# Samples' recurrent outputs and state updates, laid out anew on TensorE

## The chip, the cores and the metric

The kernel runs on one core of one Trainium2 chip. The metric is the device time of one execution in microseconds (us). Before the change the median of three runs was 1439.48 us (1436.84 to 1440.99). The engines are called as the profile calls them: PE is TensorE (PEld its weight loads), DVE VectorE, ACT ScalarE, POOL GpSimd, SP SyncE, which issues the DMAs.

## The reference, cut to what matters

One layer of a decoder: a mixer of two groups of heads (attention, and a recurrence called HGRN2), then a gated MLP. It is computed for a prompt of 1024 tokens and for 8 samples of 4 new tokens each. The change touches the recurrence of the samples alone. Each sample has a state S (128 x 128) for each of 4 heads:

```python
def hgrn_chunk(S, q, logf, kk, v):
    L = q.shape[2]
    b = jnp.cumsum(logf, axis=2)
    ...
    A = jnp.einsum('bhtk,bhsk,bhtsk->bhts', q, kk, dec)
    o = jnp.einsum('bhts,bhsv->bhtv', A, v) + jnp.einsum('bhtk,bhkv->bhtv', q * jnp.exp(b), S)
    b_last = b[:, :, -1:, :]
    S_new = jnp.exp(b_last[:, :, 0, :])[..., None] * S + jnp.einsum('bhsk,bhsv->bhkv', kk * jnp.exp(b_last - b), v)
    return S_new, o
```

For the samples the chunk is the 4 new tokens, so A is 4 x 4 for each sample; the kernel holds the eight of them in one block-diagonal matrix ATS. The two lines that matter are `o`, the samples' outputs, and the second term of `S_new`, the states' updates.

## The kernel before, in words

The trunk works through heads h = 0 to 3. For each head PE runs `attention(h)` and then `recurrence(h)`; in the latter the projections Q, K and V of head h + 1 are laid between the recurrence's small matmuls. A projection comes in three units (`unit`, L143 to L145) of 24 matmuls of 352 columns each. The last head has nothing to project; its `last_recurrence` is interleaved with the attention of the samples instead (`turn_keys`, `sample_scores`, `sample_values`). Each engine runs its instructions in the written order; what passes between engines goes through counting semaphores. A plain fp32 matmul of the program is two MATMULs in the trace, a transpose or a product of the split projections is one.

In each head the prompt's recurrence is built from levels 0 to 7. POOL takes differences of cumulated logs (`distances`, L589 to L597), ACT exponentiates them (`level`, L1225), DVE multiplies keys and queries in (`weigh`, L1535 to L1544), PE multiplies (`level`, L735 and L742), and DVE copies the products under a mask into AT (`level`, L1570, L1571). The products go through two PSUM banks, `rec[0]` and `rec[1]`, in a fixed order of uses: a use waits until the one before it in its bank has been read (`rec_free`). Levels 6 and 7 are uses 11 and 12, the samples' state updates 13 and 14, the squares of the attention's outputs 15 and 16.

The samples' steps of head h:
- `sample_levels`: ATS (32 x 32) is filled under masks by DVE (L1582). ATS is cleared once, at the start.
- `sample_outputs` on PE: one matmul with the values RI of the 32 sample tokens as weights and ATS streamed (L777), then for each of 8 samples its state SIN (128 x 128) as weights and its 4 decayed queries QD streamed (L779). The result is already turned as OR wants it: 128 partitions, 32 columns. ACT copies it to OR (L1294).
- `spread_keys` on DVE (L1589): the decayed keys KDT of the 32 tokens are multiplied by a row mask into KDM, eight copies, in each of which one sample's rows are left.
- `sample_updates` on PE: for each sample its KDM as weights and RI streamed (L788), four into each of the two banks. DVE adds them to the decayed states (L1613, eight operations).

The order of head h's recurrence, from the fifth level on: PE runs `level(h, 5)`, `sample_outputs(h)`, V unit 1, `sums(g, 1, 2)`, `level(h, 6)`, V unit 2, `level(h, 7)`, `sample_updates(h)`, `turn_half(h)` (L751), `attention_squares(h)` (L809), with g = h + 1. `sums` (L659) adds the squares of K over a head's columns into one of two banks, and waits until ACT has read the sum two before (`qk_ln`): for `sums(g, 1, 2)` that is `log(g, 1, 0)`. ACT runs `sample_outputs(h)`, the exponentials of levels 6 and 7, `log(g, 1, 0)` and `log(g, 1, 1)` (L1130, a logarithm), the eviction of V unit 1 (L1113), `log(g, 1, 2)` and `inverse(g, 1)` (L1135). DVE's `scale(g, 1, K)` (L1441) follows that, and then come levels 6 and 7, `sample_updates` and `half_turned`.

Of the kernel before, what the change touches and what calls it, by code (L numbers as in the profile page):

```python
# [22 lines left out]
P = 128  # L23
# [3 lines left out]
NB = 8  # L27
# [136 lines left out]

TA_ORDER = ["v0", "v2", "k1", "a0", "a1", "a2", "a3", "a4", "a5", "kd0", "a6", "a7", "kd2", "ri0", "ri2", "at"]
TB_ORDER = ["v1", "k0", "k2", "p0", "p1", "p2", "p3", "b4", "p4", "b5", "p5", "kd1", "b6", "p6", "b7", "p7", "ri1"]


# [83 lines left out]
def trunk(nc, io, keep, room, at):  # L254
# [6 lines left out]
    with ExitStack() as ctx:  # L261
# [20 lines left out]
        A, At = [part(21984, T), part(24032, T)], [part(23008, T), part(25056, T)]  # L282
        X = [part(19424 + j * TT, TT) for j in range(4)]
        AT = tiles(24032, NT)
        KDM = tiles(25056, NB)[0:NS]
        x = [part(X_AT[t], D) for t in range(NT + 1)]
        rb0 = part(RB_AT, TT)
        hf = part(HF_AT, TT).rearrange("p (s w) -> p s w", s=NPC)
# [55 lines left out]
        lt = sb("lt", [P, 2])  # L344
        rl = sb("rl", [P, 2])
        c1 = sb("c1", [P, 1])
        ATS = sb("ATS", [NS, NS])
        zp = [ps(f"z_ps{b}", [P, 512]) for b in range(2)]
        S = ps("S", [P, 2, T])
        TA = ps("TA", [P, 512])  # L350
# [63 lines left out]
        d_ready = sem("d_ready")  # L414
        ex_ready = sem("ex_ready")
        x_ready = sem("x_ready")
        at_clear = sem("at_clear")
        kdm_ready = sem("kdm_ready")
        rec_ready = [sem(f"rec_ready{p}") for p in range(2)]
        rec_free = [sem(f"rec_free{p}") for p in range(2)]  # L420
# [10 lines left out]
        with nc.Block() as block:  # L431
# [148 lines left out]
            @block.gpsimd  # L580
            def _(pool):
                tt = nc.gpsimd.tensor_tensor

                def distances(h, l):

                    n, w = level_tokens(l), 2 ** l // 2
                    bl, xl = blocks_of(B, 2 ** l, n), blocks_of(X[(l - 1) % 4], 2 ** l, n)
                    mid = bl[:, :, 0, w - 1:w].broadcast_to([P, n // (2 * w), w])
                    tt(xl[:, :, 0, :], mid, bl[:, :, 0, :], ALU.subtract)  # L589
                    if l > PAIRED:  # L590
                        tt(xl[:, :, 1, :], bl[:, :, 1, :], mid, ALU.subtract).then_inc(d_ready, 1)
                        return
                    if n > T:
                        rest = slice(T // (2 * w), n // (2 * w))
                        tt(xl[:, rest, 1, :], bl[:, rest, 1, :], mid[:, rest, :], ALU.subtract)
                    mids = B[:, 0:T].rearrange("p (e b s w) -> p e b s w", e=2, s=2, w=w)[:, :, :, 0, w - 1:w].broadcast_to([P, 2, HT // (2 * w), w])
                    tt(crossed(X[(l - 1) % 4], w), rights(B, w), mids, ALU.subtract).then_inc(d_ready, 1)  # L597

                def gated(h):
                    pool.wait_ge(gate_ready, h + 1)  # L600
                    tt(RG, RG, S2, ALU.mult).then_inc(rg_ready, 1)  # L601

                def attention(h):
                    gated(h)

                def recurrence(h):
                    pool.wait_ge(b_ready, h + 1)
                    pool.wait_ge(a_ready, (h + 1) * NT)
                    distances(h, 1)
                    distances(h, 2)  # L610
                    pool.wait_ge(ta_ready, ta_use(h, "a6"))
                    pool.wait_ge(tb_ready, tb_use(h, "b6"))
                    distances(h, 3)
                    pool.wait_ge(ta_ready, ta_use(h, "a7"))
                    pool.wait_ge(tb_ready, tb_use(h, "b7"))
                    nc.gpsimd.memset(AT, 0.0).then_inc(at_clear, 1)
                    pool.wait_ge(tb_ready, tb_use(h, "p6"))
                    distances(h, 4)
                    for l in (5, 6, 7):
                        u = L_USE[l - 4]  # L620
                        pool.wait_ge(rec_ready[u % 2], rec_use(h, u))
                        distances(h, l)

                for h in range(H):
                    attention(h)
                    if h == H - 1:
                        pool.wait_ge(z_ready, NPC * NCK)
                        nc.gpsimd.memset(QZ[:, :, :, :], 0.0).then_inc(qz_clear, 1)
                    recurrence(h)
                for d in range(2):  # L630
                    pool.wait_ge(mhi_ready, d + 1)
                    tt(m_lo[d][:, :, :], m_raw[:, d, :, :], m_hi[d][:, :, :].bitcast(F32), ALU.subtract).then_inc(mlo_ready, 1)

            @block.tensor
            def _(pe):
# [136 lines left out]
                def sample_outputs(h):  # L772
                    pe.wait_ge(states_in, 16 * h + 16)
                    pe.wait_ge(qd_ready, h + 1)
                    pe.wait_ge(rec_free[SG_USE % 2], rec_use(h, SG_USE))
                    bank = bank_free(h, SO_USE)
                    mm(bank[:, 0:NS], RI[0:NS, NT, :], ATS[:, :], start=True, stop=False)  # L777
                    for s in range(NB):
                        last = mm(bank[:, s * TS:(s + 1) * TS], SIN[:, s, :], QD[:, T + s * TS:T + (s + 1) * TS], start=False, stop=(s == NB - 1))  # L779
                    last.then_inc(rec_ready[SO_USE % 2], 1)  # L780

                def sample_updates(h):
                    pe.wait_ge(kdm_ready, h + 1)
                    for half in range(2):
                        u = SU_USE + half
                        bank = bank_free(h, u)
                        for j in range(4):
                            last = mm(bank[:, j * P:(j + 1) * P], KDM[:, 4 * half + j, :], RI[0:NS, NT, :], start=True, stop=True)  # L788
                        last.then_inc(rec_ready[u % 2], 1)

                def outputs(h):
                    pe.wait_ge(ta_free, ta_use(h, "at"))
# [137 lines left out]
                def recurrence(h):  # L930
# [26 lines left out]
                    level(h, 5)  # L957
                    sample_outputs(h)
                    unit(g, V_POS, 1)
                    sums(g, 1, 2)  # L960
                    level(h, 6)
                    unit(g, V_POS, 2)
# [5 lines left out]
                def last_recurrence(h):  # L968
# [26 lines left out]
                    turn_keys(7)  # L995
                    sample_outputs(h)
                    sample_scores(6)
                    level(h, 6)
                    turn_weights(0)
                    level(h, 7)  # L1000
# [92 lines left out]
            def _(act):  # L1093
# [86 lines left out]
                def output_square(h):  # L1180

                    dst = S1 if h + 1 < H else SQ3
                    act.wait_ge(rec_free[SO_USE % 2], rec_use(h, SO_USE))
                    a(dst[:, T:TT], OR[:, T:TT], ACT.Square).then_inc(sqo_ready, 1)
                    for half in range(2):
                        u = O_USE + half
                        act.wait_ge(rec_ready[u % 2], rec_use(h, u))
                        a(dst[:, 512 * half:512 * half + 512], rec[u % 2], ACT.Square).then_inc(sqo_ready, 1)
# [102 lines left out]

                def sample_outputs(h):
                    act.wait_ge(rec_ready[SO_USE % 2], rec_use(h, SO_USE))
                    a(OR[:, T:TT], rec[SO_USE % 2][:, 0:NS], ACT.Copy).then_inc(rec_free[SO_USE % 2], 1)  # L1294

                def recurrence(h):
                    g = h + 1
# [15 lines left out]
                    high(chunk_of(g, F_POS))  # L1313
                    sample_outputs(h)
                    level(h, 6), level(h, 7)
                    log(g, 1, 0), log(g, 1, 1)
                    evict(g, V_POS, 1, ZV).then_inc(z_free, 1)
                    log(g, 1, 2), inverse(g, 1)
# [3 lines left out]
                def last_recurrence(h):  # L1322
                    turned(h, 7), attended(h, 6)
                    keys(0), level(h, 1)
                    turned_rest(h, 7)
                    keys(1), level(h, 2)
                    attended(h, 7)
                    keys(2), level(h, 3)
                    keys(3), level(h, 4)
                    keys(4), keys(5), sample_exponentials(0), level(h, 5)  # L1330
                    keys(6), keys(7)
                    sample_outputs(h)
                    level(h, 6), level(h, 7)
                    sample_exponentials(1)
                    attention_square(h)
                    output_weights(0), output_weights(1)
                    attention_inverse(h)
                    output_square(h)
                    output_weights(2)
# [94 lines left out]
            def _(dve):  # L1434
# [143 lines left out]
                def sample_levels(h):  # L1578
                    bank = rec[SG_USE % 2]
                    dve.wait_ge(rec_ready[SG_USE % 2], rec_use(h, SG_USE))  # L1580
                    for l in range(SLEVELS):
                        last = v.copy_predicated(ATS[:, :], keep["slmask"][:, l, :], bank[0:NS, l * NS:(l + 1) * NS])  # L1582
                        if l < SLEVELS - 1:
                            link(last)
                    last.then_inc(rec_free[SG_USE % 2], 1)

                def spread_keys(h):
                    dve.wait_ge(tb_ready, tb_use(h, "p7"))
                    v.tensor_tensor(KDM, KDT[0:NS, NT:NT + 1, :].broadcast_to([NS, NB, P]),  # L1589
                                    keep["rowmask"][:, :].rearrange("p (b o) -> p b o", o=1).broadcast_to([NS, NB, P]), ALU.mult).then_inc(kdm_ready, 1)  # L1590

                def state_updates(h):
                    if h:
# [240 lines left out]

                v.memset(keep["eps"][:, :], EPS)
                v.memset(keep["ones"][:, :], 1.0)
                v.memset(ATS[:, :], 0.0)
                v.memset(selrow[:, :, :], 0.0)
                link(v.memset(rel[32:33, :], MASKED))
                for t in range(BATCH):  # L1840
# [1384 lines left out]
```

## Time and profile before

| | |
|---|---|
| runs before the change | 1439.48 us median of 3 (1436.84 to 1440.99) |
| profiled execution | 1441.33 us, of it the span from the first to the last instruction 1439.5 us |
| granted TensorE clock, mean over the span | 0.986 of full |
| PE / PEld busy | 1383.7 us (96%) / 1309.6 us (91%) |
| DVE / ACT / POOL busy | 1015.1 (71%) / 713.3 (50%) / 636.1 us (44%) |
| samples' outputs, L777 and L779 | 8 and 64 MATMULs, mean 282 and 254 ns |
| samples' updates, L788 | 64 MATMULs, mean 278 ns |

The page's first part gives busy time, share of the span and number of instructions of each engine. A MATMUL's duration in the trace runs from its start to its modelled end; matmuls overlap in the pipeline, so a group of sixteen of 0.25 us each can take 2 us, and the spacing of the starts is what a further one costs. The clock of PE is given as a share of full speed, and has two levels, 1.00 and 0.50. The head's recurrence with the samples' outputs stands at about 194, 333, 472 and 607 us.

### The profile page before, as it was taken

Reading aid. Unit: us, or ns where it says so; the run is one execution under the profiler, and the core shown is the slowest. Engines: PE = TensorE matmul, PEld = TensorE weight load, DVE = VectorE, ACT = ScalarE, POOL = GpSimd, SP = SyncE. Lnnn points to the kernel's source line nnn. Section 1 sums busy time; section 2 is a strip of 40 time slices with the busy share of each in tenths; the row PEclk is TensorE's granted clock in tenths of the full one; section 3 lists DMA queues with packets and bytes.
Section 4 is the critical chain, followed back from the end, with each engine's and each line's share of the span. In section 5 each row is a group of like instructions: output and inputs, shape, how many; then the busy total and the mean of one; then the engine's idle time right before and its main releaser. Section 6 shows DMA issues by size and latency. Waiting matters only on the chain.

```text
span 1439.5 us, 27690 instructions
## 1 busy us (share of the span) xinstructions
PE 1383.7 (96%) x10238; PEld 1309.6 (91%) x10238; DVE 1015.1 (71%) x1738; ACT 713.3 (50%) x1412; POOL 636.1 (44%) x416
## 2 busy tenths in 40 slices
PE   6999999999999998899989999999999999999998
PEld 5888999799889887669989999999999999999998
DVE  6448555855496557856598877778878777896952
ACT  6537554755564555354464444443444444444452
POOL 0000300030004002222149999999999975464840
PEclk9999999999999999999998999999999999999999
DMA  9221113110311032745411344334323448976862
GB/s 288 94 74 31 30 32 104 30 45 17 105 45 31 25 97 66 233 145 178 120 51 48 116 133 133 128 109 133 100 82 114 133 148 283 334 209 205 251 197 75
DMA packets 175126, 171.61 MB, mean 119 GB/s; under 512 B 9399, under 2 KB 145084, under 8 KB 175036
## 3 DMA queue, kind: packets, MB, share of 16 engines
q1 hardware_dynamic: 173790, 169.61, 37.4%
q8 instruction: 57, 0.93, 0.3%
q10 hardware_dynamic: 1246, 0.79, 0.2%
q14 instruction: 33, 0.27, 0.1%
HBM read 125.98 MB, written 44.39 MB: 118 GB/s over the span
## 4 chain that ended last, share of the span: by engine, by line
PE 47%; DVE 5%; DMA 2%; issue 1%; SPq 0%; ACT 0%; ACTq 0%; DVEq 0%
PE f_up L2389 8%; PE f_up L2391 8%; PE f_up L2390 8%; PE f_gp L2391 6%; PE f_gp L2389 6%; PE f_gp L2390 6%; DMA f_stage<-a_d 1%; PE f_dn L2389 1%; PE f_dn L2390 1%; PE f_dn L2391 1%; DMA f_ksum<-w_down 0%; DVE f_act L2991 0%; DMA a_d<-f_u 0%; DVE f_t2f L2870 0%; DVE f_t L2887 0%
## 5 line engine op out<-in xcount | busy, mean ns | idle before, releaser
L143 PE MATMUL z_ps<-h_hi,w_hi 128*128 128x352 f32 x600 | 203.0, 338 | 0.0
L145 PE MATMUL z_ps<-h_hi,w_lo 128*128 128x352 f32 x600 | 195.2, 325 | 0.0
L144 PE MATMUL z_ps<-h_lo,w_hi 128*128 128x352 f32 x600 | 194.8, 325 | 0.0
L2356 POOL TENSOR_TENSOR f_qlo<-f_raw,f_qhi 128x512 fp32r<-128x512 f32 x88 | 158.1, 1806 | 40.4 <-ACT f_qhi L2650 23.0
L2360 POOL TENSOR_TENSOR f_bring<-f_braw,f_bring 128x512 fp32r<-128x512 f32 x77 | 111.5, 1455 | 97.9 <-ACT f_bring L2681 97.7
L601 POOL TENSOR_TENSOR room<-room 128x1056 f32<-128x1056 f32 x4 | 9.7, 2436 | 311.7 <-ACT room L1269 311.7
L2356 POOL TENSOR_TENSOR f_qlo<-f_sum,f_qhi 128x512 fp32r<-128x512 f32 x66 | 120.9, 1845 | 13.0 <-ACT f_qhi L2650 13.0
L2991 DVE TENSOR_TENSOR f_act<-f_stage,f_act 128x264 fp32r<-128x264 f32 x132 | 94.7, 739 | 40.6 <-ACT f_act L2694 40.6
L143 PEld LDWEIGHTS z_ps<-h_hi,w_hi 128*128 128x128 f32 x600 | 114.7, 191 | 1.8 <-issue 1.3
L144 PEld LDWEIGHTS z_ps<-h_lo,w_hi 128*128 128x128 f32 x600 | 115.2, 192 | 0.3
L145 PEld LDWEIGHTS z_ps<-h_hi,w_lo 128*128 128x128 f32 x600 | 114.6, 191 | 0.0
L589 POOL TENSOR_TENSOR room<-room 128x512 f32<-128x512 f32 (+1 forms) x28 | 30.2, 1079 | 172.2 <-DVE room L1499 104.8
L2694 ACT ACTIVATE f_act<-f_stage 128x264 fp32r<-128x264 f32 x132 | 54.8, 421 | 97.2 <-PE f_gp L2391 36.1
L1113 ACT ACTIVATE room<-z_ps 128x352 f32<-128x352 f32 x81 | 37.2, 459 | 126.7 <-PE z_ps L145 117.7
L2650 ACT ACTIVATE f_qhi<-f_raw 128x512 fp32r<-128x512 f32 x88 | 54.8, 625 | 84.3 <-PE f_up L2391 44.3
L2389 PE MATMUL f_gp<-f_act,f_bring 128*128 128x264 f32 x231 | 66.2, 286 | 1.3 <-DVE f_act L2991 1.3
L2389 PE MATMUL f_up<-f_act,f_bring 128*128 128x264 f32 x231 | 65.7, 284 | 0.0
L2390 PE MATMUL f_gp<-f_act,f_bring 128*128 128x264 f32 x231 | 65.6, 284 | 0.0
L2391 PE MATMUL f_gp<-f_act,f_bring 128*128 128x264 f32 x231 | 65.6, 284 | 0.0
L2390 PE MATMUL f_up<-f_act,f_bring 128*128 128x264 f32 x231 | 65.5, 284 | 0.0
L2391 PE MATMUL f_up<-f_act,f_bring 128*128 128x264 f32 x231 | 65.4, 283 | 0.0
L2650 ACT ACTIVATE f_qhi<-f_sum 128x512 fp32r<-128x512 f32 x66 | 41.2, 627 | 38.3 <-PE f_up L2391 34.6
(470 smaller groups left out, 5007.0 us busy)
## 6 DMA issues: line engine op xcount, KB each, us to landing
f_stage<-a_d SPq DMA_DIRECT2D x132, 132.0 KB, 3.1
w_raw<-w_in SPq DMA_DIRECT2D x28, 512.0 KB, 3.9
a_d<-f_u SPq DMA_DIRECT2D x11, 1056.0 KB, 9.1
f_raw<-w_gate SPq DMA_DIRECT2D x22, 512.0 KB, 5.8
f_raw<-w_up SPq DMA_DIRECT2D x22, 512.0 KB, 5.0
f_braw<-w_down SPq DMA_DIRECT2D x44, 256.0 KB, 3.8
f_ksum<-w_down SPq DMA_DIRECT2D x33, 256.0 KB, 3.2
s_d<-f_ksum SPq DMA_DIRECT2D x11, 768.0 KB
```

The source lines that it names most:

```text
L143: nc.tensor.matmul(out, whi[:, k, :], hi[:, k, :], start=(k == 0), stop=False)
L144: nc.tensor.matmul(out, whi[:, k, :], lo[:, k, :], start=False, stop=False)
L145: last = nc.tensor.matmul(out, wlo[:, k, :], hi[:, k, :], start=False, stop=(k == chunks - 1))
L1113: return a(dst[:, piece(n)], bank_of(k)[:, 0:PW], ACT.Copy)
L2356: tt(qlo[i][:, :, :], source(b, i), qhi[i][:, :, :].bitcast(F32), ALU.subtract).then_inc(aw_ready, 1)
L2360: tt(ring[q % SLOTS][:, 1, :, :], braw[q % 8][:, :, :], ring[q % SLOTS][:, 0, :, :].bitcast(F32), ALU.subtract).then_inc(aw_ready, 1)
L2389: mm(out, wh, xh, start=first, stop=False, skip_group_check=goes_on)
L2390: mm(out, wh, xl, start=False, stop=False, skip_group_check=goes_on)
L2391: return mm(out, wl, xh, start=False, stop=last, skip_group_check=goes_on)
L2650: a(qhi[i][:, :, :], source(b, i), ACT.Copy).then_inc(ah_ready, 1)
L2694: a(acts[s % 8][:, 0, :], src, ACT.Copy).then_inc(th_ready, 1)
L2991: v.tensor_tensor(acts[s % 8][:, 1, :], src, acts[s % 8][:, 0, :].bitcast(F32), ALU.subtract).then_inc(tl_ready, 1)
```

## The change

In `sample_outputs` weights and stream change places. ATS becomes 32 x 256: each sample's four columns stand 32 apart (two halves of four samples), and the rest must be zero, so POOL clears it in every head. It is now the weights, and RI is streamed: two matmuls. Then each sample's 4 queries are the weights, put in one of four groups of 32 columns of the array (`tile_position`), and its state is streamed, 128 columns. The result has a token to a partition and must be turned: ACT copies it to OSM, PE transposes it in two halves (`turn_sample`, behind V unit 1), and ACT copies the needed columns to OR (`sample_turned`, behind level 7). In the last head `turn_sample` stands behind `sample_scores(6)`.

In the updates the values are masked instead of the keys: RIM holds four masked copies in rows 0 to 31 (samples 0 to 3) and four in rows 32 to 63 (samples 4 to 7), KD2 a second copy of the keys in rows 32 to 63. Each matmul streams the masked values of two samples, 256 columns, and both banks are waited for first.

```diff
-TA_ORDER = [..., "ri0", "ri2", "at"]
+TA_ORDER = [..., "ri0", "ri2", "so", "at"]
...
-        KDM = tiles(25056, NB)[0:NS]
+        RIM = room[0:2 * NS, 25056:25056 + 4 * P].rearrange("p (s c) -> p s c", c=P)
+        KD2 = room[NS:2 * NS, 25568:25568 + P]
...
-        ATS = sb("ATS", [NS, NS])
+        ATS = room[0:NS, 23648:23648 + 2 * P]
+        OSM = part(25696, 2 * P)
...
                     pool.wait_ge(tb_ready, tb_use(h, "p6"))
+                    nc.gpsimd.memset(ATS, 0.0).then_inc(ats_clear, 1)
                     distances(h, 4)
...
-                    mm(bank[:, 0:NS], RI[0:NS, NT, :], ATS[:, :], start=True, stop=False)
+                    for half in range(2):
+                        mm(bank[:, half * P:(half + 1) * P], ATS[:, half * P:(half + 1) * P], RI[0:NS, NT, :], start=(half == 0), stop=False, skip_group_check=True)
                     for s in range(NB):
-                        last = mm(bank[:, s * TS:(s + 1) * TS], SIN[:, s, :], QD[:, T + s * TS:T + (s + 1) * TS], start=False, stop=(s == NB - 1))
+                        half, row = s // 4, 32 * (s % 4)
+                        last = mm(bank[row:row + TS, half * P:(half + 1) * P], QD[:, T + s * TS:T + (s + 1) * TS], SIN[:, s, :], start=False, stop=(s >= 4),
+                                  tile_position=(0, row), skip_group_check=True)
                     last.then_inc(rec_ready[SO_USE % 2], 1)
+
+                def turn_sample(h):
+
+                    pe.wait_ge(rec_free[SO_USE % 2], rec_use(h, SO_USE))
+                    pe.wait_ge(ta_free, ta_use(h, "so") - 1)
+                    for half in range(2):
+                        last = nc.tensor.transpose(TA[:, half * P:(half + 1) * P], OSM[:, half * P:(half + 1) * P], ident[:, :])
+                    last.then_inc(ta_ready, 1)
 
                 def sample_updates(h):
                     pe.wait_ge(kdm_ready, h + 1)
-                    for half in range(2):
-                        u = SU_USE + half
-                        bank = bank_free(h, u)
-                        for j in range(4):
-                            last = mm(bank[:, j * P:(j + 1) * P], KDM[:, 4 * half + j, :], RI[0:NS, NT, :], start=True, stop=True)
-                        last.then_inc(rec_ready[u % 2], 1)
+                    banks = [bank_free(h, SU_USE + half) for half in range(2)]
+                    for j in range(0, 4, 2):
+                        for half in range(2):
+                            rows = slice(NS * half, NS * half + NS)
+                            last = mm(banks[half][:, j * P:(j + 2) * P], KD2 if half else KDT[0:NS, NT, :], RIM[rows, j:j + 2, :], start=True, stop=True)
+                            if j == 2:
+                                last.then_inc(rec_ready[(SU_USE + half) % 2], 1)
...
                     unit(g, V_POS, 1)
+                    turn_sample(h)
                     sums(g, 1, 2)
...
                     sample_scores(6)
+                    turn_sample(h)
                     level(h, 6)
...
                 def output_square(h):
...
-                    act.wait_ge(rec_free[SO_USE % 2], rec_use(h, SO_USE))
+                    act.wait_ge(ta_free, ta_use(h, "so"))
...
-                    a(OR[:, T:TT], rec[SO_USE % 2][:, 0:NS], ACT.Copy).then_inc(rec_free[SO_USE % 2], 1)
+                    a(OSM, rec[SO_USE % 2][:, 0:2 * P], ACT.Copy).then_inc(rec_free[SO_USE % 2], 1)
+
+                def sample_turned(h):
+                    act.wait_ge(ta_ready, ta_use(h, "so"))
+                    a(OR[:, T:TT].rearrange("p (s t) -> p s t", t=TS), TA[:, 0:2 * P].rearrange("p (s r) -> p s r", r=32)[:, :, 0:TS], ACT.Copy).then_inc(ta_free, 1)
...
                     level(h, 6), level(h, 7)
+                    sample_turned(h)
                     log(g, 1, 0), log(g, 1, 1)
...
                     level(h, 6), level(h, 7)
+                    sample_turned(h)
                     sample_exponentials(1)
...
                     dve.wait_ge(rec_ready[SG_USE % 2], rec_use(h, SG_USE))
+                    dve.wait_ge(ats_clear, h + 1)
...
                 def spread_keys(h):
                     dve.wait_ge(tb_ready, tb_use(h, "p7"))
-                    v.tensor_tensor(KDM, KDT[0:NS, NT:NT + 1, :].broadcast_to([NS, NB, P]),
-                                    keep["rowmask"][:, :].rearrange("p (b o) -> p b o", o=1).broadcast_to([NS, NB, P]), ALU.mult).then_inc(kdm_ready, 1)
+                    for half in range(2):
+                        mask = keep["rowmask"][:, 4 * half:4 * half + 4].rearrange("p (b o) -> p b o", o=1).broadcast_to([NS, 4, P])
+                        v.tensor_tensor(RIM[NS * half:NS * half + NS], RI[0:NS, NT:NT + 1, :].broadcast_to([NS, 4, P]), mask, ALU.mult)
+                    v.tensor_copy(KD2, KDT[0:NS, NT, :]).then_inc(kdm_ready, 1)
```

## Rows read from the trace of the kernel before

**Rows 1.** The page: busy time by engine; the chain that ended last, by engine.
```profile
PE 1383.7 (96%) x10238; PEld 1309.6 (91%) x10238; DVE 1015.1 (71%) x1738; ACT 713.3 (50%) x1412; POOL 636.1 (44%) x416
...
PE 47%; DVE 5%; DMA 2%; issue 1%; SPq 0%; ACT 0%; ACTq 0%; DVEq 0%
```
**Rows 2.** Timeline, head 2: start us, us, engine, line, operation, tiles, count [idle before].
```profile
471.75 0.40 PE L777 MATMUL S<-ATS,room 32*128 32x32 f32 x2
...
472.08 1.95 PE L779 MATMUL S<-room 128*128 128x4 f32 x16
...
474.06 0.20 ACT L1294 ACTIVATE room<-S 128x32 f32<-128x32 f32 x1 [2.88 <-PE S L779]
474.16 2.00 ACT L1225 ACTIVATE room<-room 128x1024 f32<-128x1024 f32 x2
...
476.18 1.28 ACT L1130 ACT_TABLE_LOAD   x1
...
477.47 1.00 ACT L1130 ACTIVATE room<-S,eps 128x352 f32<-128x352 f32 x2
...
478.17 0.83 PE L659 MATMUL S<-room,blk 128*128 128x352 f32 x2 [0.19 <-ACT room L1130]
```
**Rows 3.** Timeline, the same stretch of head 0: its first and last step.
```profile
193.85 0.40 PE L777 MATMUL S<-ATS,room 32*128 32x32 f32 x2
...
201.46 0.75 PE L659 MATMUL S<-room,blk 128*128 128x352 f32 x2
```
**Rows 4.** Windows, heads 0 and 2: us, busy by engine, granted clock, DMA.
```profile
197.00:198.00 1.00, 1.00 (x5) 1.00 (x4) 0.66 (x2) 1.00 (x2) 0.00 (x0) 0.50 0.00 0
...
474.00:478.00 4.00, 3.98 (x25) 3.69 (x24) 2.76 (x5) 3.90 (x6) 0.00 (x0) 1.00 0.00 0
```
**Rows 5.** Timeline, ACT at the start of head 1's attention.
```profile
221.10 0.47 ACT L1113 ACTIVATE room<-z_ps 128x352 f32<-128x352 f32 x1 [3.02 <-PE z_ps L145]
221.46 1.05 ACT L1105 ACTIVATE w_hi<-w_raw 128x1024 fp32r<-128x1024 f32 x1
222.52 1.28 ACT L1195 ACT_TABLE_LOAD   x1
```
**Rows 6.** Timeline, head 0 from its state updates to the squares.
```profile
207.59 2.09 PE L788 MATMUL S<-room 32*128 32x128 f32 x16
...
208.04 0.43 DVE L1571 COPY_PREDICATED room<-turnmask,S 128x256 f32<-128x256 int32 x1
208.85 2.16 DVE L1613 SCALAR_TENSOR_TENSOR room<-room,ends,S 128x128 f32<-128x128 f32 x8 [0.38 <-PE S L788]
209.61 0.66 PE L751 MATMUL TA<-ident,room 128*128 128x128 f32 x4
...
211.06 0.30 PEld L809 LDWEIGHTS S<-room,ones 128*128 128x128 f32 x2 [0.67 <-DVE room L1613]
```
**Rows 7.** Timeline, fp32 matmuls in parts of the array.
```profile
139.65 1.99 PE L690 MATMUL S<-room 64*128 64x512 f32 x8 [1.15 <-ACT room L1143]
...
202.14 0.49 PEld L742 LDWEIGHTS S<-room 128*32 128x32 f32 x32 [0.49 <-issue]
...
616.25 1.92 PE L862 MATMUL S<-s_V,s_PT 128*32 128x512 f32 x16
```
**Rows 8.** Timeline, the last head.
```profile
599.01 1.62 PEld L735 LDWEIGHTS S<-room 128*128 128x128 f32 x8 [1.23 <-DVE room L1544]
...
610.35 0.69 DVE L1535 TENSOR_TENSOR room<-room 128x512 f32<-128x512 f32 x1 [2.91 <-ACT room L1225]
...
619.84 2.15 DVE L1613 SCALAR_TENSOR_TENSOR room<-room,ends,S 128x128 f32<-128x128 f32 x8
...
622.05 0.30 PEld L809 LDWEIGHTS S<-room,ones 128*128 128x128 f32 x2 [0.67 <-DVE room L1613]
```
**Rows 9.** Line L1589: duration ns min/median/max, first and last start.
```profile
L1589 DVE TENSOR_TENSOR room<-room,rowmask x4: 1206/1499/1503, 180.6 to 591.9; 32x1024 f32<-32x1024 f32 x4
```
**Rows 10.** Timeline, POOL in head 0.
```profile
174.25 1.04 POOL L589 TENSOR_TENSOR room<-room 128x512 f32<-128x512 f32 x1 [9.39 <-PE S L735]
```

More of the change, by code:

```diff
@@ L163 @@
 PLACED = TOTAL_AT + TT
-TA_ORDER = ["v0", "v2", "k1", "a0", "a1", "a2", "a3", "a4", "a5", "kd0", "a6", "a7", "kd2", "ri0", "ri2", "at"]
+TA_ORDER = ["v0", "v2", "k1", "a0", "a1", "a2", "a3", "a4", "a5", "kd0", "a6", "a7", "kd2", "ri0", "ri2", "so", "at"]
 TB_ORDER = ["v1", "k0", "k2", "p0", "p1", "p2", "p3", "b4", "p4", "b5", "p5", "kd1", "b6", "p6", "b7", "p7", "ri1"]
@@ L416, in trunk @@
         x_ready = sem("x_ready")
-        at_clear = sem("at_clear")
+        at_clear, ats_clear = sem("at_clear"), sem("ats_clear")
         kdm_ready = sem("kdm_ready")
@@ L1580, in sample_levels @@
                     dve.wait_ge(rec_ready[SG_USE % 2], rec_use(h, SG_USE))
+                    dve.wait_ge(ats_clear, h + 1)
+                    spread = ATS.rearrange("p (s r) -> p s r", r=32)[:, :, 0:TS]
                     for l in range(SLEVELS):
-                        last = v.copy_predicated(ATS[:, :], keep["slmask"][:, l, :], bank[0:NS, l * NS:(l + 1) * NS])
+                        last = v.copy_predicated(spread, keep["slmask"][:, l, :].rearrange("p (s t) -> p s t", t=TS),
+                                                 bank[0:NS, l * NS:(l + 1) * NS].rearrange("p (s t) -> p s t", t=TS))
                         if l < SLEVELS - 1:
@@ L1836, in _ @@
                 v.memset(keep["ones"][:, :], 1.0)
-                v.memset(ATS[:, :], 0.0)
                 v.memset(selrow[:, :, :], 0.0)
```

## The prediction, made before the change was run

> **What bounds the kernel now.** I read the page's busy times first: PE is busy for 96% of the span and carries most of the chain that ended last [rows 1]. So a matmul saved is worth its time, but only where PE isn't made to wait. Next the timeline of one head's recurrence. In head 2 the samples' outputs run from 471.75 to 474.03 (L777, L779), V unit 1 follows, and `sums(g, 1, 2)` starts at 478.17 after a short wait for ACT's logarithm L1130 [rows 2]. Call x the start of L777: the sums come at x + 6.42. In that head PE and ACT arrive together: after the outputs ACT copies (0.20 us), does two exponentials (2.00), loads the logarithm's table (1.28) and takes the first logarithm (two of them end 1.00 after 477.47, the first about 0.55), and 0.15 later PE goes on. In head 0 the same stretch lasts 7.61 us (193.85 to 201.46) [rows 3], and head 1 repeats it. The windows say why: V unit 1 ran at a granted clock of 0.50 in head 0 and of 1.00 in head 2 [rows 4]. Last, the end of the recurrence: PE's second half of `attention_squares` waits 0.67 us for DVE's eight additions L1613, and these wait 0.38 us for PE's updates L788 [rows 6]. There DVE sets the pace, not PE.
>
> **The samples' outputs.** Removed: two passes of L777 and sixteen of L779, 2.28 us from first start to last end [rows 2]. Added: two matmuls with 32 rows, four passes. L788 has that shape, 16 passes in 2.09 us [rows 6], so 0.12 us apart with a tail of 0.27; four end after 0.63. Then sixteen passes of 128 columns in four column groups. No row has just this; the nearest is L862, sixteen passes of 512 columns in four groups in 1.92 us [rows 7], which is 0.12 a pass, and a quarter of the columns gives 0.03: about 0.48, with a tail some 0.57. Together 1.2 us, a gain of 1.08. If the groups did not overlap, sixteen passes at 0.12 would give 2.6 us in all, a loss of 0.3; if the last part were free, the gain were 1.65. I take 1.08, since L862 has the same four groups. The change of array layout in front is in this: L742 waits 0.49 us at such a change [rows 7], but the old order had its own: L777 uses 32 rows and L779 128 [rows 2].
>
> V unit 1 runs 24 matmuls of 352 columns in 3.95 us in head 2 [rows 2], so a pass of 512 would take about 0.24 there and sixteen 3.8; L862 did them in 1.92 [rows 7], twice as fast. The Trainium skill, "TensorEngine Tiling (Array Packing)", When to Use Tiling, names this very swap of stationary and streaming operands and allows four column tiles up to fourfold. By it the sixteen passes would take some 0.25 us less here, 1 us over four heads; the trace shows half that speed in fp32, and the sum goes by the row.
>
> **The turn and what waits for it.** After V unit 1 (3.95 us) PE has two transposes. L751 does four in 0.66 us [rows 6]: 0.13 each, the last result 0.25 behind the unit, at x + 5.4. ACT's copy for OR stands in front of `log(g, 1, 0)`, so it waits for this, and behind it are queued both logarithms of K, the eviction of V unit 1, the last logarithm and the inverse. PE's sums wait for the first logarithm. The exponentials of levels 6 and 7 are over long before; the table load is not. At the start of attention a table load starts at 222.52, right behind a copy that had followed another copy that waited 3.02 us for PE [rows 5]: the load was not taken ahead, though ACT was idle. So behind the turn come a copy of 0.20, the load of 1.28, a logarithm of 0.55 and 0.2 of latencies [rows 2]: 2.25 us in which PE stands still, and the sums start at x + 7.65. Against 6.42 head 2 loses 1.2; heads 0 and 1, which were slowed to 7.61, lose nothing. From the sums on the order is as before, so nothing is made up.
>
> The Trainium skill, "ScalarE: Activation LUTs", What ACT_TABLE_LOAD costs, adds a drain to every load and comes to 2.66 us; by it each head would lose another 1.38 us. The trace has the logarithm 0.01 us behind the load's end [rows 2], so the load counts 1.28.
>
> ACT's copy of 128 x 256 to OSM lies between L1294's 0.20 [rows 2] and the 0.47 of 128 x 352 [rows 5]; V unit 1 hides it in heads 0 to 2.
>
> **The updates.** PE's eight matmuls become four, eight passes of 256 columns, half of them in rows 0 to 31 and half in rows 32 to 63. L690 ran eight passes of 512 columns in two such row groups in 1.99 us [rows 7]; at half the columns about 1.1. But the first of them now waits for both banks, and bank 0 comes free when DVE has copied level 7 (L1571 ends at 208.47) [rows 6]. Before, PE started at 207.59, and the first half needed only level 6. So PE starts at 208.55 and ends about 209.65, near the 209.61 of before. What is late next is DVE: as the two row groups run side by side, neither bank is done before the end, and L1613 starts at about 209.75 and not at 208.85. Its 2.16 us are unchanged and PE's squares wait for it [rows 6]: 0.9 us lost in each of heads 0 to 2. If the passes took half as long it were 0.35; if they ran one after the other at 0.25 it were 1.9. I take 0.9, by L690.
>
> **The last head.** Here DVE is the pace: PE waits 1.23 us for it before level 4 [rows 8]. `spread_keys` becomes two halves of L1589's 1.2 to 1.5 us [rows 9] and a small copy, 0.3 more by estimate (0 to 0.5), and that counts here. After the outputs DVE waited 2.91 us for ACT's exponential [rows 8]; that ends 1.08 earlier less 0.18 for the wider copy. Together 0.6 gained. L1613 started with no wait at 619.84 [rows 8], so the later end of the updates is hidden behind DVE's own work.
>
> In heads 0 to 2 the 0.3 us of `spread_keys` are hidden as long as DVE stays ahead of PE, else they cost 0.3 a head. POOL's added clearing comes in front of level 4's differences; POOL then idles 9.39 us [rows 10], so it costs nothing. The masks into ATS keep their number. No DMA is added or moved.
>
> **The clock.** The fall in heads 0 and 1 came behind 1.95 us in which PE streamed 4 columns at a time [rows 3, 4]. Now it streams 128, so I expect no fall there. But PE's new idle 2.25 us may bring one in V unit 2. In head 0 the unit took 7.61 less the outputs' 2.28, 5.33 us, against 3.95, so a fall costs 1.4. I count one in three heads.
>
> **The sum.** Heads 0 and 1: 0 + 0.9 each; head 2: 1.2 + 0.9; head 3: -0.6; together +3.3. One fall: +1.4. So +4.7 on the profiled execution's 1441.33: 1446.0. This execution lies 1.85 us above the median of the runs; +4.7 on 1439.48 gives 1444.2. A run with fewer falls than the profiled one loses 1.2 more for each that it did not have. I predict 1445.0.
>
> **Rivals.**
> - The table load is taken before the copy's wait. Then the wait is 1.28 shorter: heads 0 and 1 gain 1.24 each, head 2 nothing, and with the updates and head 3 it is -0.4: 1439 to 1441. For it: the copies of [rows 5] run with no load of their own, so the load could stand ahead of one. Against it: [rows 5].
> - Falls of the clock behind the new idle time in all three heads: 2.8 more, 1448. For it: a stretch of little streaming lowered it in heads 0 and 1. Against it: the granted clock stayed at 1.00 in head 2.
> - PE alone decides, and the kernel is faster. Its place is the sums: if PE's wait behind the turn is below 1.0 us, x + 5.4 and the wait come before x + 6.42 and each head gains. With no wait there and none at the squares: outputs -1.08 in four heads, the two falls gone -2.4, updates -0.9 in four heads, turns +0.75: about -10, 1431. For it: PE's 96%. Against it: the wait for L1130 already stands in [rows 2].
> - The change doesn't do what it says: column groups run one after the other. 1.4 a head more: 1450. Against it: L862.
>
> **How the numbers follow.** The forecast with none to two falls has 0.55, the early load 0.16, the clock in all heads 0.13, PE alone 0.09, no overlap 0.07. The likeliest case gives 1445.0. The range 1439 to 1449.5 holds the early load, three falls and the bounds of the updates; it leaves out PE alone and most of no overlap. A measurement of this kernel tells about 0.3% from no change, 4.3 us. Slower by more, over 1443.8: 0.43 of the forecast's share, the clock and no overlap, 0.63. Faster: 0.09. Within: the rest, 0.28.
>
> **What would show it.** In the timeline after: L659 of `sums(g, 1, 2)` idle about 2.2 us, ended by L1130, with the table load between ACT's turned copy and it; outputs of about 1.2 us; the updates' first matmul after L1571, and L1613 0.9 later against it than before; V unit 1 at 1.00. The prediction is wrong if the load stands before the copy, if the sums don't wait, or if L1613 starts within 0.4 us of its old distance from level 7.

## The result and the profile after

After the change the kernel takes 1456.11 us (median of 4 runs, 1453.75 to 1457.32), beside it the kernel before 1440.24 (4 runs): ratio 1.0102, interval 1.0085 to 1.012. It is 15.9 us slower. The prediction was 1445.0, with a range up to 1449.5: the sign was right, the size was not. The profiled execution took 1457.32 us, its span 1455.5, 16.0 more than the span before.

The page, busy time by engine, and the chain by engine [rows 1]:

```profile
PE 1387.4 (95%) x10222; PEld 1306.9 (90%) x10222; DVE 1015.9 (70%) x1745; ACT 714.8 (49%) x1416; POOL 642.6 (44%) x420
...
PE 47%; DVE 5%; DMA 2%; issue 1%; SPq 0%; ACT 0%; ACTq 0%; DVEq 0%
```

PE has 16 instructions fewer and is busy 3.7 us longer: the page alone hints that matmuls got slower, not that there are more. The timeline of head 2, the same stretch as [rows 2]:

```profile
480.64 0.71 PE L781 MATMUL S<-room 32*128 32x128 f32 x4
...
481.28 0.62 PE L784 MATMUL S<-room 128*4 128x128 f32 x16
...
481.97 0.38 ACT L1311 ACTIVATE room<-S 128x256 f32<-128x256 f32 x1 [1.88 <-PE S L784]
482.25 2.00 ACT L1242 ACTIVATE room<-room 128x1024 f32<-128x1024 f32 x2
...
485.77 0.38 PE L793 MATMUL TA<-ident,room 128*128 128x128 f32 x2
486.19 0.20 ACT L1315 ACTIVATE room<-TA 128x32 f32<-128x32 f32 x1 [1.95 <-PE TA L793]
486.40 1.28 ACT L1147 ACT_TABLE_LOAD   x1
...
487.70 1.00 ACT L1147 ACTIVATE room<-S,eps 128x352 f32<-128x352 f32 x2
488.40 0.83 PE L662 MATMUL S<-room,blk 128*128 128x352 f32 x2 [2.24 <-ACT room L1147]
```

The outputs take 1.26 us (480.64 to 481.90) instead of 2.28. Their sixteen passes L784 start in fours, one in each column group, and end after 0.62 us; sixteen plain passes of the same width on the whole array took 1.95 in the kernel before (head 0):

```profile
186.05 1.95 PE L735 MATMUL S<-room 128*128 128x128 f32 x16
```

Then ACT stands 1.95 us in its queue, behind the copy of the turned outputs, with its table load not begun, and PE stands 2.24 us. The sums come at x + 7.76.

The timeline of head 0 at its state updates [rows 6]:

```profile
210.89 0.43 DVE L1594 COPY_PREDICATED room<-turnmask,S 128x256 f32<-128x256 int32 x1
...
211.47 1.13 PE L802 MATMUL S<-room 32*128 32x256 f32 x8 [0.96 <-DVE room L1594]
...
213.03 2.16 DVE L1641 SCALAR_TENSOR_TENSOR room<-room,ends,S 128x128 f32<-128x128 f32 x8 [1.70 <-PE S L802]
...
215.24 0.30 PEld L824 LDWEIGHTS S<-room,ones 128*128 128x128 f32 x2 [0.67 <-DVE room L1641]
```

So far the order of events is as foretold. What is not foretold is in the windows: first V unit 2 of heads 0, 1 and 2, then the stretch from the updates to the next scores, in columns as [rows 4] (length, busy time by engine, granted clock, DMA):

```profile
205.06:209.29 4.23, 4.23 (x27) 4.23 (x24) 1.96 (x3) 3.18 (x3) 0.00 (x0) 0.88 0.00 0
346.39:351.58 5.19, 5.19 (x27) 5.19 (x24) 2.00 (x3) 3.33 (x4) 0.00 (x0) 0.70 0.14 39
489.85:495.00 5.15, 5.15 (x28) 5.15 (x24) 2.00 (x3) 3.30 (x3) 0.00 (x0) 0.71 0.13 37
211.47:216.30 4.83, 3.72 (x17) 1.76 (x17) 2.76 (x9) 0.82 (x1) 0.00 (x0) 1.00 0.02 5
353.75:359.81 6.06, 5.30 (x16) 2.24 (x16) 2.76 (x9) 1.51 (x2) 0.00 (x0) 0.72 0.00 0
497.17:503.22 6.05, 5.30 (x16) 2.30 (x16) 2.76 (x9) 1.46 (x2) 0.00 (x0) 0.72 0.00 0
```

The same stretches before the change:

```profile
202.68:206.44 3.76, 3.76 (x28) 3.76 (x24) 1.20 (x1) 3.44 (x4) 0.00 (x0) 1.00 0.45 130
...
207.59:212.12 4.53, 4.53 (x27) 2.92 (x25) 3.53 (x11) 0.82 (x1) 0.00 (x0) 1.00 0.01 2
```

V unit 2 fell to 1.2 GHz for part of its time in all three heads (in head 0 the fall lies mostly in front of it, over the sums and level 6), and in heads 1 and 2 the clock fell a second time around the squares: five falls, each behind one of the two new waits. From the starts of the same lines in both traces, after less before, in us:

| | head 0 | head 1 | head 2 | foretold |
|---|---|---|---|---|
| outputs' start to sums | 0.14 | 0.13 | 1.33 | 0, 0, 1.2 |
| sums to level 7 | 1.52 | 1.61 | 1.51 | 1.4 once |
| level 7 to the next scores | 1.32 | 2.56 | 2.55 | 0.9 each |

The last head, from its outputs to the squares, lost 0.70 where 0.6 was to be gained, and 2.13 came between head 2's scores and the last head's outputs, for which no step of the prediction had more than 0.3.

### The profile page after: what moved, and what is told of

The parts are those of the page before. It is cut to its first block, busy times and chain, and to the rows that moved or that the text cites. A ratio compares the mean times of both kernels' runs of the same rounds, so it can differ in the third digit from the quotient of the medians.

```text
span 1455.5 us, 27681 instructions
## 1 busy us (share of the span) xinstructions
PE 1387.4 (95%) x10222; PEld 1306.9 (90%) x10222; DVE 1015.9 (70%) x1745; ACT 714.8 (49%) x1416; POOL 642.6 (44%) x420
## 4 chain that ended last, share of the span: by engine, by line
PE 47%; DVE 5%; DMA 2%; issue 1%; SPq 0%; ACT 0%; ACTq 0%; DVEq 0%
PE f_up L2416 8%; PE f_up L2418 8%; PE f_up L2417 8%; PE f_gp L2418 6%; PE f_gp L2416 6%; PE f_gp L2417 6%; DMA f_stage<-a_d 1%; PE f_dn L2416 1%; PE f_dn L2417 1%; PE f_dn L2418 1%; DMA f_ksum<-w_down 0%; DVE f_act L3018 0%; DVE f_conv L3012 0%; DMA a_d<-f_u 0%; DVE f_t2f L2897 0%
## 5 line engine op out<-in xcount | busy, mean ns | idle before, releaser
L2387 POOL TENSOR_TENSOR f_bring<-f_braw,f_bring 128x512 fp32r<-128x512 f32 x77 | 115.5, 1508 | 94.0 <-ACT f_bring L2708 93.8
```

The lines of the kernel that those rows point to most:

```text
L2387: tt(ring[q % SLOTS][:, 1, :, :], braw[q % 8][:, :, :], ring[q % SLOTS][:, 0, :, :].bitcast(F32), ALU.subtract).then_inc(aw_ready, 1)
```

## The experiments

Theory T: the loss is the two new waits and the falls of the clock that follow them. Rival R: the new matmuls themselves, in small row and column groups, lower the clock, wait or no wait.

**Each wait taken away, one at a time and together.** The turn is moved behind V unit 2 (the last head is left alone):

```diff
 unit(g, V_POS, 1)
-turn_sample(h)
 sums(g, 1, 2)
 level(h, 6)
 unit(g, V_POS, 2)
+turn_sample(h)
...
-sample_turned(h)
 log(g, 1, 0), log(g, 1, 1)
...
 evict(g, V_POS, 2, ZV).then_inc(z_free, 1)
+sample_turned(h)
```

> The changed kernel, with PE's two transposes of the turned outputs moved behind V unit 2 (in front of level 7) and ACT's copy of them moved behind the eviction of V unit 2, in heads 0 to 2. Theory T (the loss is the two new waits, and the falls of the clock that follow the idle time): PE no longer stands 2.24 us in front of the sums, which come about 5.7 us after the outputs' start instead of 7.76, and V unit 2 runs at a granted clock of 1.00: 2.05 + 1.5 us in each of three heads, 10.6 in all, about 1445.5. The 0.96 us wait of the updates and the falls around the squares stay. Rival R (the small column and row groups lower the clock, whatever PE waits for): only the 2.05 a head goes, V unit 2 stays at half the clock, about 1450. Rival S (ACT's queue is late all the same): the wait moves to level 7 or to the evictions, 1454 or more.

The updates are done one half after the other:

```diff
-banks = [bank_free(h, SU_USE + half) for half in range(2)]
-for j in range(0, 4, 2):
-    for half in range(2):
+for half in range(2):
+    bank = bank_free(h, SU_USE + half)
+    for j in range(0, 4, 2):
...
```

> The changed kernel, with the state updates done one half after the other again, so that the first half waits only for the bank that level 6 left; two samples in each matmul still. Theory T: the first update starts about 0.95 us earlier against level 7, DVE's eight additions start about 0.9 earlier, and the second fall of the clock, around the squares of heads 1 and 2, goes: 3 times 0.95 and 2 times 1.2, about 5.3 us, 1451. Rival R (the layouts lower the clock): the waits alone, 2.9 us, 1453. Rival D (DVE is late at this place for another cause, the spread of the keys for one): no change, 1456.

> The changed kernel with both edits: the turned outputs behind V unit 2, and the state updates one half after the other. Theory T: both new waits are gone, the sums come 5.7 us after the outputs' start against 7.6, 7.6 and 6.4 before the change, and the clock stays up behind them: 1.9 + 1.9 + 0.7 us faster than the kernel before in heads 0 to 2, and between 0.6 gained and 2.5 lost in the last head: 1435 to 1439. Rival R (the layouts lower the clock): 1445 or more, with the granted clock at half behind the outputs or the updates in each head.

Measured (the kernel before beside them: 1440.03): the turn late, 2 us below what T expected, 1443.64 (ratio 1.0012, interval 0.9999 to 1.0026); halves 1444.86 (1.0031, 1.0018 to 1.0043); both, at the upper end of T's figure, 1439.16 (0.9991, 0.9982 to 1.0). Of PE's waits, those on the sums, on the updates and on the squares, first of the turn late, then of halves (us in total, times, longest):

```profile
PE S L824 <- DVE room L1641: 3.4, 4, 1.1
PE S L802 <- DVE room L1594: 2.9, 3, 1.0
...
PE S L662 <- ACT room L1147: 1.0, 3, 0.3
```

```profile
PE S L662 <- ACT room L1146: 6.7, 3, 2.2
...
PE S L823 <- DVE room L1640: 1.0, 2, 0.8
```

Windows of the turn late, V unit 2 of head 1 and the squares of heads 1 and 2:

```profile
339.59:343.35 3.76, 3.76 (x28) 3.76 (x24) 1.20 (x1) 3.45 (x4) 0.00 (x0) 1.00 0.56 161
...
345.74:351.78 6.04, 5.29 (x17) 2.17 (x17) 2.75 (x9) 1.55 (x2) 0.00 (x0) 0.72 0.00 0
485.68:491.71 6.03, 5.27 (x16) 2.15 (x16) 2.76 (x9) 1.54 (x2) 0.00 (x0) 0.72 0.00 0
```

Windows of halves, V unit 2 of heads 1 and 2 and the squares of heads 0 and 1:

```profile
343.12:348.45 5.33, 5.33 (x28) 5.33 (x24) 2.01 (x3) 3.44 (x4) 0.00 (x0) 0.68 0.16 46
484.71:489.26 4.55, 4.55 (x27) 4.55 (x24) 2.01 (x3) 3.18 (x3) 0.00 (x0) 0.81 0.03 9
206.87:213.17 6.30, 6.09 (x18) 2.67 (x17) 3.53 (x11) 1.54 (x2) 0.00 (x0) 0.75 0.01 1
349.60:354.10 4.50, 4.50 (x19) 2.34 (x17) 3.53 (x11) 0.82 (x1) 0.00 (x0) 1.00 0.00 0
```

Windows of both, V unit 2 and the squares of head 1:

```profile
339.32:343.08 3.76, 3.76 (x29) 3.76 (x24) 1.20 (x1) 3.44 (x4) 0.00 (x0) 1.00 0.56 161
...
344.44:348.94 4.50, 4.50 (x18) 2.34 (x16) 3.53 (x11) 0.82 (x1) 0.00 (x0) 1.00 0.00 0
```

The falls stay where the wait stays and go where it goes, except in head 0 of halves: V unit 2 ran at 1.00 there behind a wait of 2.25 us, and the clock fell at the squares, where PE waited only 0.20. With both edits the six stretches ran at 1.00, with the same small matmuls in them: R, in which the wait plays no part, falls. The sizes are not additive: the turn was worth 12.5 us, the halves 11.3, both 17.0. Halves gained 6 more than expected (1444.9 for 1451); its trace has 9 stretches at half clock over the whole span and the changed kernel's 15, and some of those stand where neither edit reaches, so I don't assign all of it.

**The old matmuls with a late logarithm.** The kernel before, with ACT's queue in another order:

```diff
-log(g, 1, 0), log(g, 1, 1)
 evict(g, V_POS, 1, ZV).then_inc(z_free, 1)
+log(g, 1, 0), log(g, 1, 1)
 log(g, 1, 2), inverse(g, 1)
```

> The kernel before, with its old matmuls, and one edit: ACT evicts V unit 1 ahead of the two logarithms of K instead of behind them, so that they wait for PE as they do in the changed kernel. Theory T: PE stands about 2.3 us in front of the sums, as in the changed kernel, and the granted clock falls in V unit 2 behind it: 2.5 us of wait and 1.5 of clock in each of three heads, about 12 us, 1452. Rival R (the new layouts lower the clock): the wait alone, about 7.5 us, 1447.5, with V unit 2 at 1.00.

Measured: 1447.12 (ratio 1.0051, interval 1.0033 to 1.007). PE waits for the sums as in the changed kernel:

```profile
PE S L659 <- ACT room L1130: 7.5, 3, 2.5
```

Yet V unit 2 ran at 1.00 in all three heads. Heads 0 and 1 (head 2 is like them):

```profile
206.15:209.94 3.79, 3.79 (x30) 3.79 (x24) 1.23 (x1) 3.45 (x4) 0.00 (x0) 1.00 0.00 0
346.41:350.18 3.77, 3.77 (x30) 3.77 (x24) 1.21 (x1) 3.44 (x4) 0.00 (x0) 1.00 0.17 47
```

The median lost 7.1 us, about the wait alone. The profiled execution took 1452.69 (the six runs go from 1445.47 to 1453.1); what it lost beyond the wait lies in the last head, 3.0 between outputs and squares, and behind it, not behind the sums. T's number (1452) missed for the median, and R's 1447.5 came out, though R had fallen. Two further executions of the same kernel were profiled.

> The kernel before with its late logarithm again, for a second profile: V unit 2 ran at 1.00 in all three heads of the first one, though the stretch between the last matmul of V unit 1 and the first of V unit 2 was 4.13 us, as long as where the changed kernel's clock fell. If a wait alone can lower the clock and not every wait does (theory A), V unit 2 takes 5.2 us instead of 3.8 in at least one of the heads here and in the look beside this one. If the new layouts are needed for it (theory B), it takes 3.8 in all of them.

> The same once more: three further heads. Theory A: a fall of the clock in V unit 2 in at least one of the six heads of both looks. Theory B: in none.

Measured: 1445.96 and 1450.06, one run each. The first had no fall there, the second had one, in head 2: sums, level 6 and V unit 2 in one window,

```profile
487.12:494.90 7.78, 7.78 (x75) 6.46 (x75) 2.01 (x3) 4.63 (x6) 0.00 (x0) 0.78 0.04 10
```

So a fall can follow such a wait with the old matmuls too: in 1 of 9 heads (V unit 1 in front of it had run partly at half speed as well). In the changed kernel one followed in 3 of 3, in halves in 2 of 3.

**PE kept streaming during the waits.** Twelve matmuls whose result nobody uses behind the turn, and in a second kernel five more in front of the updates:

```diff
 turn_sample(h)
+filler(g, 1, 12)
 sums(g, 1, 2)
...
 level(h, 7)
+filler(g, 2, 5)
 sample_updates(h)
...
+def filler(g, n, count):
+    ck, k = chunk_of(g, V_POS), unit_of(g, V_POS, n + 1)
+    pe.wait_ge(z_free, k - 1)
+    for j in range(count):
+        mm(zp[k % 2][:, 0:PW], whi[ck % 2][:, j % 8, :], hh[:, j % 8, piece(n)], start=True, stop=True)
```

> The changed kernel with twelve matmuls of 352 columns, whose result nobody uses, put behind the two transposes of the turned outputs, so that PE streams during most of the 2.24 us in which it waits for the logarithm; the sums can't start earlier. Theory (the granted clock falls because PE streams too little between the outputs and V unit 2): the three falls behind the turn go and the time falls by 1.5 us a head, to about 1451.5, or lower where the later falls go with them. Rival R (the layouts of the new outputs lower the clock): falls as before, 1456. Rival W (PE is made later by the added matmuls): above 1456.

> The same, with five more such matmuls in front of the state updates, where PE waits 0.96 us for level 7's mask. Both waits are kept and only PE's standing still is taken out. Theory: no fall of the clock in heads 0 to 2 behind the outputs or around the squares; what is left against the kernel before are the waits, (0.1 + 0.1 + 1.3) + 3 times 0.95 and the last head: 1445 to 1448. Rival R: falls as in the changed kernel, 1454 to 1457.

Measured: 1449.21 (ratio 1.0054, interval 1.0036 to 1.0072) and 1446.62 (1.0045, 1.0028 to 1.0062), beside 1440.7. In the first V unit 2 ran at 1.00 in all three heads, and in heads 0 to 2 one fall was left, at head 0's squares. The windows of the second, V unit 2 and the updates to the scores of heads 0 and 1:

```profile
203.73:207.49 3.76, 3.76 (x29) 3.76 (x24) 1.21 (x1) 3.44 (x4) 0.00 (x0) 1.00 0.19 56
344.44:348.20 3.76, 3.76 (x29) 3.76 (x24) 1.20 (x1) 3.45 (x4) 0.00 (x0) 1.00 0.21 60
...
209.67:214.50 4.83, 3.72 (x18) 1.75 (x17) 2.76 (x9) 0.82 (x1) 0.00 (x0) 1.00 0.01 2
350.39:354.86 4.47, 3.71 (x18) 1.75 (x17) 2.76 (x9) 0.82 (x1) 0.00 (x0) 1.00 0.00 0
```

Head 2 is like head 1. Nothing starts earlier than in the changed kernel except by the clock, and work was added, and the kernel is 10 us faster against the kernel before (+5.9 instead of +15.9). Of that +5.9 the waits cost 4.9 in the profile: 0.14, 0.14 and 1.33 to the sums and 1.33, 0.98 and 0.98 behind level 7. Another 1.0 lies between head 2's scores and the last head's squares: 1.88 lost in front of the outputs, 0.89 gained behind them. No run splits the 1.88; the updates alone (below) lost 1.39 there, 0.41 of it where PE waited 0.52 us for DVE instead of 0.10. Of the other 10 most is PE at 1.2 GHz.

**Streaming added elsewhere.** Six such matmuls between the outputs and V unit 1, `filler(g, 0, 6)`, which give back the 1.0 us that the new outputs took out, while the wait stays idle.

> The changed kernel with six matmuls of 352 columns, whose result nobody uses, between the samples' outputs and V unit 1; the 2.24 us in which PE stands in front of the sums, and the wait of the updates, stay as they are. They put back the 1.0 us of streaming that the new outputs took out, without their old layout. Theory A (too little streaming in the whole stretch lowers the clock, wherever in it PE stands still): V unit 2 runs at 1.00 as in the kernel before with its late logarithm; 1.0 us a head is added and 1.5 a head taken away, 1454 to 1455. Theory B (the new layouts followed by a wait lower it, whatever streams besides): the falls behind the turn stay, 1459.

Measured: 1459.54 (ratio 1.0131, interval 1.0114 to 1.0148), as theory B had it. V unit 2 of heads 0, 1 and 2:

```profile
204.25:208.01 3.76, 3.76 (x29) 3.76 (x24) 1.20 (x1) 3.45 (x4) 0.00 (x0) 1.00 0.00 0
348.61:353.94 5.33, 5.33 (x29) 5.33 (x24) 2.01 (x3) 3.44 (x4) 0.00 (x0) 0.68 0.01 3
493.63:498.23 4.60, 4.60 (x27) 4.60 (x24) 2.01 (x3) 3.18 (x3) 0.00 (x0) 0.81 0.00 0
```

A fall in 2 of 3 heads: streaming that does not stand in the wait itself does not prevent it. But the reading that B puts on it, that the layouts are needed, is contradicted by the one fall with the old matmuls.

The profiles together: behind the wait for the sums the clock fell in 7 of 9 heads with the new outputs (the changed kernel, halves, this one) and in 1 of 9 with the old ones; with that wait taken out or filled, in none of 15. Around the squares it fell in 7 of 12 heads with the new outputs and the updates' wait (the changed kernel, the turn late, the twelve fillers, this one), in none of 3 with that wait and the old outputs (the updates alone, below), and in 1 of 12 where that wait was taken out or filled. So standing still matters, and it brings a fall far more often with the new outputs than with the old. By what they do so, and why a given wait brings a fall and another of the same length does not, stays open.

**The parts alone.** The new updates in the kernel before (`sample_updates`, `spread_keys`, RIM and KD2 of the change, nothing else):

> The kernel before with the changed state updates alone (masked values, two samples in each matmul, both banks waited for at the start); the outputs are the old ones. Theory (wait plus a clock that falls only where waits and short matmuls lie close together): 0.96 us of wait in each of heads 0 to 2 and up to 0.7 in the last, 3 to 4 us, 1443.5, and no fall around the squares of heads 0 to 2, since nothing else stands still there. Rival R (the two-sample matmuls in row groups bring the falls themselves): two or three falls there of 1.2 to 1.5 us as well, 1447.

And the new outputs with the late turn and the updates of before (KDM again; OSM moves to a part of room that is free there):

> The changed outputs alone, with the turn behind V unit 2, and the state updates of before (keys spread by DVE, one sample in each matmul, one half after the other). Theory: the new updates give nothing, since PE waits for their second bank all the same, and cost DVE a little; with the old ones the 0.35 us that PE waits for DVE at the squares and the 0.7 us lost before the last head's updates go: about 1.5 us below the kernel with both edits, 1437.5. Rival (two samples in each matmul save PE time): 1440 or more.

Measured: the updates alone 1444.1 (ratio 1.0032, interval 1.0019 to 1.0045), as the theory had it, and at the squares the clock stayed at 1.00 in all three heads. Head 1's:

```profile
347.40:351.88 4.48, 3.72 (x17) 1.75 (x17) 2.76 (x9) 0.82 (x1) 0.00 (x0) 1.00 0.00 0
```

The outputs alone 1437.97 (0.9983, 0.9974 to 0.9992), faster than before the change; against the two edits together (0.9991) the intervals overlap, so the new updates add nothing that shows. One half after the other, as in the kernel with both edits, their eight passes of 256 columns take as long as the sixteen of 128 before (2.09 [rows 6]):

```profile
206.73 2.06 PE L802 MATMUL S<-room 32*128 32x256 f32 x8
```

Only with the two row groups in turn do they take 1.13, and that order waits 0.96 for both banks first: 2.09 again.

The timeline of head 0 in the kernel with the outputs alone:

```profile
195.34 0.38 ACT L1309 ACTIVATE room<-S 128x256 f32<-128x256 f32 x1 [1.88 <-PE S L783]
195.62 2.00 ACT L1240 ACTIVATE room<-room 128x1024 f32<-128x1024 f32 x2
...
197.63 1.28 ACT L1145 ACT_TABLE_LOAD   x1
...
198.93 1.00 ACT L1145 ACTIVATE room<-S,eps 128x352 f32<-128x352 f32 x2
...
199.63 0.83 PE L661 MATMUL S<-room,blk 128*128 128x352 f32 x2 [0.32 <-ACT room L1145]
```

The table load follows the exponentials at once, and the sums come 5.62 us after the outputs' start. Heads 0, 1 and 2 gain 2.00, 2.01 and 0.81 there and give back 0.29, 0.29 and 0.19 for the transposes.

## Why the prediction was wrong

- **The outputs**: foretold 1.2 us, measured 1.26. The 0.12 us a pass of L862 [rows 7] held, at a quarter of the columns. The Trainium skill, "TensorEngine Tiling (Array Packing)", Theoretical Speedup, gives four column tiles up to four times the speed. The trace agrees: four of the sixteen passes start together, the next four 0.11 us later, and passes on the whole array start 0.11 apart one by one (L735). The prediction read half that speed, since it set L862's plain fp32 passes beside V unit 1's. Those are products of split operands and start 0.16 us apart; a plain pass of the same 352 columns takes 0.30 (L659). So the further 0.25 us was not there to gain.
- **The turn**: foretold x + 7.65, measured x + 7.76, with the table load behind the copy. The logarithm began 0.02 us behind the load's end (486.40 + 1.28 to 487.70), so the drain that the Trainium skill, "ScalarE: Activation LUTs", What ACT_TABLE_LOAD costs, adds is not in this trace.
- **The updates**: foretold 0.9 a head, measured 0.97 in heads 1 and 2 where the clock stood (the updates alone), 1.32 in head 0. No run explains the 0.35 more of head 0.
- **The last head**: foretold -0.6, of it 0.9 gained behind the outputs and 0.3 lost to the spread. From the outputs to the squares it gained 0.89, 0.89 and 0.86 in three kernels that have that head's new outputs (the turn late, the one with both fillers, the outputs alone). The spread with its copy put DVE's next additions 1.54 us behind its start, L1589 1.14, so 0.4 for 0.3. The changed kernel's own profile had a fall of the clock in that stretch and lost 0.70; the kernel before had one there too, which cost it little (14.25 us, against 14.20 in the two later profiles of the late logarithm, which have none). What no step had is the 1.88 in front of the last head's outputs.
- **The clock, the step that failed.** The prediction put it: "I count one in three heads", 1.4 us. There were three behind the turn, 4.6 us, and two more at the squares, 1.6 each, which no step and no rival had; the rival with all three behind the turn, 1448, was given 0.13 and was itself too low. The prediction laid the falls of heads 0 and 1 to slow streaming in front of V unit 1 [rows 3, 4] and expected none there after. That part held: V unit 1 ran at 1.00 in all 24 heads of the eight kernels with the new outputs, and partly at 0.50 in 6 of 15 heads of the five executions with the old ones. For a fall behind idle time it had no row, so its one in three was a guess, and for the updates' wait it counted none. The fillers show that standing still brings falls too.

So the sum's +3.3 for waits and the last head stands against +5.9 measured with the clock kept up (to the sums 0.4 more than foretold, behind level 7 0.6, in the last head 1.6), and its +1.4 for the clock against some 10. Of those 10 the five falls of heads 0 to 2 are 7.7 in the profile (1.4 to 1.6 each, the two stretches less their lengths with the fillers in); the rest lies in the last head and in falls that also come and go in the kernel before.

## What to carry to other kernels

Where PE sets the time, a new wait of PE costs its length and may cost a lowered clock behind it, some 1.5 us each time here whether the wait was 2.24 or 0.96 us; reckon with anything from no fall to one at each place where a wait is added (with the new outputs there were 14 in 21 such places, with the old ones 1 in 12), rather than with one guessed count. Moving the consumer of a turned result behind the next long block of matmuls took away both costs, and made the shorter outputs pay at last. Before counting matmuls saved, count their columns and see what they wait for: the updates have half the passes at twice the columns, which took as long as before, and the order that does run two of them side by side gave back in waiting what it saved.

## What the runs showed of the hardware

- Adding useless work made a kernel faster: 17 matmuls a head in PE's waits took 1456.1 to 1446.6, since V unit 2 and the squares then ran at 2.4 GHz (1.00) instead of partly at 1.2.
- The 2.2 to 2.5 us of standing still in front of the sums brought a fall in V unit 2 or just ahead of it in 7 of 9 heads of three kernels with the new outputs, in 1 of 9 heads with the old ones. Streaming added in front of V unit 1, and not in the wait itself, did not prevent it in 2 of 3.
- Taking one wait away removed more stretches at half clock than those right behind it: 15 in the whole trace with both waits, 9 and 10 with one, 8 with none. These are single executions, and the kernel before, which has neither wait, shows 11, so the counts are rough; the medians, which move by more than the waits do, point the same way.
- Four column groups gave fourfold in plain fp32: sixteen passes of 128 columns in 0.62 us, against 1.95 on the whole array, each time with the last pass's own 0.27 in it.
